# Places of layer 1's input and output weight sections, and the order of the modulation parts, in a two-layer hybrid encoder

### What does this kernel compute?

```python
for l in range(DEPTH):                       # DEPTH = 2
    ada = cond @ w_ada[l] + b_ada[l]         # cond = silu(c)
    shift, scale, gate = jnp.split(ada, 3, axis=-1)
    h = _rms(x) * norm_gain[l]
    h = h * (1.0 + scale[:, None, :]) + shift[:, None, :]
    proj = h @ w_in[l]                       # q 512, k 128, v 128, g_attn 512, u 512, v_gm 512, g_gm 512
    q, k, v, g_attn, u, v_gm, g_gm = jnp.split(proj, splits, axis=-1)
    attn = _windowed_gqa(q, k, v, q_gain[l], k_gain[l], sink[l])   # +-128 tokens, softmax with a sink
    gm = _chunked_gmlp(u, v_gm, w_s[l], b_s[l])                    # u * (w_s @ rms(v_gm) + b_s), chunks of 128
    y = jnp.concatenate([attn * jax.nn.silu(g_attn), gm * jax.nn.silu(g_gm)], axis=-1)
    x = x + gate[:, None, :] * (y @ w_out[l])
```

### What does the change do?

Layer 1's sections rotate: ga goes to the place of layer 0's q, gg to that of ga, u to that of gg, vg to that of u; half 0 of layer 1's Wout goes to the place of layer 0's vg, and half 1 to that of layer 0's half 0. The load of ga moves to the end of step 7, u directly behind gg, vg behind the store of the residual block, and half 0 of Wout to the end of step 8. The first modulation part of a step moves behind the second output product, into another PSUM bank, and the modulation pieces (and in step 4 the load of kv and q) are issued once the next unit's x has landed.

```diff
--- before.py
+++ after.py
@@ -174,6 +174,9 @@
         woff[0, k] = WA[:, 8 * c:8 * (c + n)].rearrange("p (k n) -> p k n", k=8)
         woff[1, k] = woff[0, k]
     at = 0
+    for k, old in (("ga", "q"), ("gg", "ga"), ("u", "gg"), ("vg", "u")):
+        woff[1, k] = woff[0, old]
+    wo = {(0, 0): Wout[:, 0], (0, 1): Wout[:, 1], (1, 0): woff[0, "vg"], (1, 1): Wout[:, 0]}
     for k in ("kv", "q"):
         n = SECS[k][1]
         woff[1, k] = WB[:, at:at + 8 * n].rearrange("p (k n) -> p k n", k=8)
@@ -493,7 +496,7 @@
                 else:
                     pe.wait_ge(s_ygm, 2 * p.g + i + 1)
                     y = yTm[:, c - 4, i * 128:(i + 1) * 128]
-                m = nc.tensor.matmul(o[:], lhsT=y, rhs=Wout[:, hf, c, :],
+                m = nc.tensor.matmul(o[:], lhsT=y, rhs=wo[p.l, hf][:, c, :],
                                      start=(c == 0), stop=(c == 7))
             m.then_inc(s_out, 1)
             drained[bk] = (s_oa, 4 * p.g + 2 * i + hf + 1)
@@ -512,7 +515,6 @@
             score(a, 0, 1, 0)
             out(prev, 1, 0, bB)
             k_proj(kvs[0], bC)
-            ada1(g, 0, bA)
             weigh(a, 0, 0)
             vgm(a, 0, bD)
             score(a, 0, 1, 1)
@@ -522,6 +524,7 @@
             if b:
                 project(b, "q", 0, bB, s_q, s_qn)
             score(a, 1, 0, 0)
+            ada1(g, 0, bD)
             weigh(a, 0, 1)
             v_proj(kvs[0], bC)
             project(a, "u", 1, bD, s_u, s_ug)
@@ -1437,11 +1440,12 @@
         def load_sec(l, k):
             nc.gpsimd.dma_start(out=woff[l, k], in_=w_in[k][l]).then_inc(d_w[k], 16)
 
+        def load_half(l, h):
+            nc.gpsimd.dma_start(out=wo[l, h], in_=w_out[l, h]).then_inc(d_wo[h], 16)
+
         def load_wout(l):
             for h in range(2):
-                if l:
-                    po.wait_ge(s_out, 35 + h)
-                nc.gpsimd.dma_start(out=Wout[:, h], in_=w_out[l, h]).then_inc(d_wo[h], 16)
+                load_half(l, h)
 
         def load_x(n):
             for i in range(2):
@@ -1497,17 +1501,15 @@
             weight(prev, 1)
             if g == 8:
                 po.wait_ge(s_ga, 18)
-                load_sec(1, "ga")
+                load_sec(1, "gg")
                 po.wait_ge(s_gg, 18)
-                load_sec(1, "gg")
+                load_sec(1, "u")
             if g == 9:
-                load_wout(1)
+                po.wait_ge(s_out, 35)
+                load_half(1, 1)
             for n in kvs[:-1]:
                 copy_k(n, 0)
                 copy_k(n, 1)
-            if g == 8:
-                po.wait_ge(s_u, 18)
-                load_sec(1, "u")
             if len(kvs) == 1:
                 copy_k(kvs[0], 0)
                 copy_k(kvs[0], 1)
@@ -1515,10 +1517,10 @@
             if len(kvs) == 2:
                 copy_k(kvs[1], 0)
                 copy_k(kvs[1], 1)
-            if g == 2:
-
+            if g in (2, 3, 4):
+                n = after(prev.unit)
                 for i in range(2):
-                    po.wait_ge(*x_buf(units[6], i)[1:])
+                    po.wait_ge(*x_buf(n, i)[1:])
             if g in (2, 3):
                 for pc in range(4 * g - 4, 4 * g):
                     load_ada1(pc)
@@ -1526,9 +1528,15 @@
                 po.wait_ge(s_ada1, 12)
                 load_sec(1, "kv")
                 load_sec(1, "q")
+            if g == 7:
+                po.wait_ge(s_q, 18)
+                load_sec(1, "ga")
             if g == 8:
+                po.wait_ge(*stored(prev.unit, 1))
+                po.wait_ge(s_u, 18)
+                load_sec(1, "vg")
                 po.wait_ge(s_vg, 18)
-                load_sec(1, "vg")
+                load_half(1, 0)
 
         def opening():
             p0, p1 = pairs[0:2]
```

### What does the profiler show before the change?

How to read it: one execution, slowest core, us unless ns; L and a number is a source line. 1 busy time by engine, 2 the same in 40 slices (tenths; PEclk the granted TensorE clock), 3 DMA queues, 4 the chain that set the end, 5 groups by cost and what they waited for, 6 DMA issues and landing times.

```text
span 652.0 us, 14165 instructions; the slowest of 8 cores (644.0 to 652.0 us)
## 1 busy us (share of the span) xinstructions
PE 593.8 (91%) x4760; PEld 418.5 (64%) x4829; DVE 430.8 (66%) x769; ACT 401.4 (62%) x762; POOL 130.3 (20%) x162
## 2 busy tenths in 40 slices
PE   0158899999999999999999989999999999999996
PEld 0047676576767677676767666767676767767662
DVE  0274465857767585858597856768585959494866
ACT  2123867557757475857676665757575858575661
POOL 6023100402231211111112313020202020212110
PEclk9997999999999999999999999999999999999999
DMA  8999998784699364323346958432314131301002
GB/s 147 207 201 164 202 197 158 141 196 80 145 185 182 82 116 114 106 76 87 82 115 120 209 111 142 150 113 42 113 48 109 50 92 72 95 35 52 20 16 97
DMA packets 45442, 76.05 MB, mean 117 GB/s; under 512 B 30516, under 2 KB 30644, under 8 KB 43452
## 3 DMA queue, kind: packets, MB, share of 16 engines
q0 software_dynamic: 6624, 31.98, 29.7%
q1 hardware_dynamic: 38748, 43.16, 22.9%
HBM read 79.07 MB, written 17.83 MB: 149 GB/s over the span
## 4 chain that ended last, share of the span: by engine, by line
PE 77%; DMA 10%; DVE 4%; issue 3%; ACT 2%; SPq 1%; POOL 0%; another core or an unknown queue 0%; DVEq 0%; ACTq 0%; POOLq 0%
PE ps L416 32%; PE ps L496 16%; PE ps L427 8%; PE ps L463 6%; PE ps L479 6%; DMA sb_xres<-xin 4%; DMA x<-sb_xres 2%; DMA sb_xres<-x 2%; PE ps L385 2%; PE ps L402 2%; DMA sb_WB<-ada 2%; PE ps L440 1%; PE ps L448 1%; PE ps L436 1%; DVE sb_hT L1081 1%
## 5 line engine op out<-in xcount | busy, mean ns | idle before, releaser
L416 PE MATMUL ps<-sb_hT,sb_WA 128*128 128x256 bf16 x1920 | 224.3, 274 | 3.3 <-ACT sb_sg L782 2.0
L416 PEld LDWEIGHTS ps<-sb_hT,sb_WA 128*128 128x128 bf16 x1920 | 187.8, 98 | 30.0 <-issue 4.5
L840 ACT ACTIVATE sb_PT<-ps 128x512 bf16<-128x512 f32 x204 | 115.0, 588 | 19.9 <-PE ps L463 19.6
L1477 POOL COPY sb_Kz<-sb_Kn 64x1536 bf16<-64x1536 bf16 (+1 forms) x40 | 56.5, 1412 | 218.6 <-DVE sb_Kn L1095 216.0
L1489 POOL TENSOR_TENSOR sb_rden<-sb_rden,sb_sg 128x512 f32<-128x512 f32 x34 | 39.2, 1154 | 209.8 <-ACT sb_rden L849 209.4
L463 PE MATMUL ps<-sb_Qz,sb_Kz 128*128 128x256 bf16 x408 | 70.1, 274 | 2.6 <-ACT sb_PT L840 2.4
L496 PE MATMUL ps<-sb_Wout,sb_yTm 128*128 128x512 bf16 x271 | 69.7, 379 | 0.0
L496 PE MATMUL ps<-sb_Wout,sb_yTa 128*128 128x512 bf16 x251 | 66.1, 382 | 2.8 <-DVE sb_yTa L1171 1.5
L427 PE MATMUL ps<-sb_WA,sb_hT 128*128 128x512 bf16 x260 | 63.5, 379 | 0.7
L1183 DVE TENSOR_TENSOR ps<-ps,sb_gate_bc 128x512 f32<-128x512 f32 x68 | 47.1, 693 | 20.5 <-PE ps L496 20.3
L1146 DVE SCALAR_TENSOR_TENSOR sb_Qz<-ps,sb_cols,sb_tq 64x512 bf16<-64x512 f32 x68 | 51.0, 749 | 8.5 <-ACT sb_tq L832 7.6
(11 more groups left out here) (115 smaller groups left out, 729.1 us busy)
## 6 DMA issues: line engine op xcount, KB each, us to landing
x<-sb_xres SPq DMA_DIRECT2D x18, 512.0 KB, 4.4
sb_xres<-x SPq DMA_DIRECT2D x17, 512.0 KB, 4.0
out<-sb_xres SPq DMA_DIRECT2D x16, 512.0 KB, 2.6
sb_WB<-ada POOLq DMA_DIRECT2D x12, 512.0 KB, 11.7
sb_xres<-xin SPq DMA_DIRECT2D x12, 512.0 KB, 6.2
sb_Wout<-w_out POOLq DMA_DIRECT2D x4, 1024.0 KB, 38.2
sb_xres<-xin POOLq DMA_DIRECT2D x6, 512.0 KB, 59.2
sb_Wout<-ada POOLq DMA_DIRECT2D x4, 512.0 KB, 24.9
```

What stands on the lines that cost most here:

```text
L416: m = nc.tensor.matmul(pj[:, jj * 256:(jj + 1) * 256], lhsT=W[:, kc, c0:c0 + 128], rhs=H[:, kc, :], start=(kc == 0), stop=(kc == 7))
L840: nc.scalar.activation(out=PT[kv * 3 + r][:], in_=ps[3 + t % 2][:], func=AF.Exp).then_inc(s_pt, 1)
L1477: nc.gpsimd.tensor_copy(out=Kz[kv][half, :, c:c + n.w], in_=bass.AP(tensor=v.tensor, offset=v.offset, ap=[list(v.ap[0]), [0, 6], list(v.ap ...
```

### What were the times without the change?

| what | before |
|---|---|
| time, median of 3 runs | 649.26 us (648.34 to 650.32) |
| the profiled execution's own time | 653.16 us |
| its spans, cores 0 to 7 | 645.1, 651.0, 652.0, 645.9, 647.3, 646.0, 644.0, 646.5 us |
| their granted TensorE clock | 0.999, 0.990, 0.992, 0.997, 0.997, 1.000, 1.000, 1.000 |
| the page's core | core 2 |
| busy: PE, DVE, ACT, POOL | 91%, 66%, 62%, 20% |
| PE waiting for modulation weights (DMA sb_WB<-ada) | 0.8 us, once |

### What was expected?

TensorE was taken to bound the kernel, so only its pauses could pay: -4.8 - 0.8 = -5.6 us, 652.0 to 646.4 us. With faster timed runs (649.26 us) and a floor, about -3.3 us was taken: 646.0 us, range 643.3 to 649.6.

### What happened to the run time?

The kernel needs nearly the same time, 0.32% less.

The changed kernel took 647.99 us (median of 13 runs, 647.44 to 648.62), the kernel before 650.29 us over the 13 runs beside it, of which the first three had given the 649.26 us at the head of this document. The ratio is 0.9968, with a 95% interval of 0.9959 to 0.9978: faster by 0.32%, or about 2.1 us. The runs also lie closer together: 1.2 us from the lowest to the highest, where the kernel before had 2.0 us in its first three alone.

A forecast was written before the change was run, and what follows sets the result against it.

The forecast's parts named there:

- Step 8: Reload of a residual block crowded by layer 1's u and vg; nearly all of 4.8 us (3.1 pause, 1.7 clock) should go.
- The sum of 5.6 us for core 2, both places together: On the page's core, 4.8 us from step 8 plus 0.8 us from steps 2 to 4, 652.0 to 646.4 us.
- The estimate of 8 to 11 us for the reload: Step 8: the reload meets only the rest of u and vg's beginning, so 8 to 11 us replace 14.97 us.
- Step 3: Second place, given as steps 2 to 4: the later modulation part removes a 0.8 us wait for its weights.
- the floor: Whole kernel: the cores without the pause, at 644.0 to 647.3 us, limit the gain; about -3.3 us was taken.
- The rivals: Steps 7, 8 and bank D: ga meets x loads, Wout slows the reload, projection waits; 651.5 us, slower 0.12.
- The third part of that rival: Step 8: the earlier load of half a Wout still slows the residual block's reload; no separate size, slower 0.12.

### Why was the prediction right about the cause and wrong about the size?

**The main cause.** The time is that of the slowest of 8 cores, and before the change nearly every run had a core that lost time (a span above 648 us in 59 of 67 runs, and in none of 22 runs of the changed kernel): in its two profiles TensorE stood still in step 3 for a 512 KB modulation piece, or in step 8 because ScalarE waited for a residual block that was loaded beside the weights. The change ends both: from a store of a residual block near 157 us to the end, two of eight cores took 494.1 and 494.4 us before and the four cleanest 488.6 to 488.7 us; after the change all eight took 488.7 to 488.8 us. It measured 0.9968 (0.9959 to 0.9978) of the time before; the later modulation part alone measured 0.9993 (0.9978 to 1.0008), the rotation of the weight places alone 1.0000 (0.9985 to 1.0015), and the modulation's later place together with its loads held back until x has landed, without the rotation, 0.9988 (0.9974 to 1.0002). The gains do not add up: with one pause gone, a core with another pause sets the time. With the loads that cause the pauses left out altogether the ratio was 0.9959 (0.9945 to 0.9973), no better than the change within the intervals.

**Step 8 was read right but for one step.** The prediction said that layer 1's u and vg crowd the reload of a residual block, that ScalarE waits for it in its written order, and that ga's earlier and u's earlier load and vg's later one free it. On core 2 the reload had taken 14.97 us and TensorE had idled 3.1 us with an estimated 1.7 us more for its clock; in the changed kernel's profile the reload took 3.5 us on the slowest core and TensorE did not idle there. The sum of 5.6 us for core 2, both places together, was good: the core had lost 494.4 - 488.6 = 5.8 us. One step of it missed: vg was not issued later, but 23.5 us behind the first weight load of step 8 on every core, as before; which of the earlier loads frees the reload was not tried alone. The estimate of 8 to 11 us for the reload was too cautious: at 366 to 369 us GpSimd's queue had nothing under way any more, where it had had 82.7% of the DMA engines.

**Step 3 was named, but mis-sized.** The prediction took 0.8 us for the wait for modulation weights, from core 2, the one core that the profile's page shows. On core 1 the same wait was 2.39 us, and the clock behind it, at 0.59 and 0.72 in two stretches of 5 us, cost 3.1 us more: 5.5 us, which made core 1's span 651.0 us. If the change had ended only the pause of step 8, core 1 would have kept the time at 651.0 + 1.1 = 652.1 us in that execution (1.1 us is what a run's time has over its slowest span). Without the loss core 1 would have ended at 651.0 - 5.5 = 645.5 us, among the other cores.

**The step that failed is the last one,** from a clean core to the time. The prediction took the cores without the pause, at 644.0 to 647.3 us, as the floor, and then 646.0 us, a value from the middle of them. The time is the slowest of these cores plus what the run's own time has over the span, 653.16 - 652.0 = 1.1 us here: 647.3 + 1.1 = 648.4 us. Measured: 647.99 us. All numbers for this stood in the table. (Core 4, at 647.3 us, had itself lost 0.9 us. With each core's losses taken off, the latest would have ended at 646.5 us, and the time would be 647.6 us.) So the gain was forecast at 3.3 us, or 0.50%, and is 0.32%. The 649.26 us it started from was low as well: over 13 runs the kernel before took 650.29 us, and from there the forecast 646.0 us is 4.3 us away, twice the 2.1 us measured.

**What sets the time now** lies ahead of step 3. In the changed kernel's profile, SyncE stores a residual block at these times, on the fastest core (0) and on the slowest (1):

```profile
155.63 0.52 SPq L1606 DMA_DIRECT2D x<-sb_xres  x1
158.41 0.51 SPq L1606 DMA_DIRECT2D x<-sb_xres  x1
```

The cores are 2.8 us apart here and 2.9 us apart at the end (644.3 and 647.2 us). For all cores, the same store and what each takes from there to its end (us):

| core | 0 | 1 | 2 | 3 | 4 | 5 | 6 | 7 |
|---|---|---|---|---|---|---|---|---|
| before: store at | 156.55 | 156.86 | 157.61 | 157.29 | 157.82 | 157.35 | 155.43 | 157.41 |
| before: from there to the end | 488.6 | 494.1 | 494.4 | 488.6 | 489.5 | 488.7 | 488.6 | 489.1 |
| after: store at | 155.63 | 158.41 | 156.50 | 157.46 | 155.85 | 157.20 | 156.59 | 157.37 |
| after: from there to the end | 488.7 | 488.8 | 488.7 | 488.7 | 488.7 | 488.8 | 488.8 | 488.7 |

After the change each core takes 488.7 or 488.8 us, and only the opening still spreads them; the change itself costs a clean core 0.1 to 0.2 us. What spreads them in the opening was not tried.

**A place that the prediction did not name.** It gave no effect to the modulation loads that now wait for x. Without these waits, beside the change in the same set, the kernel took 649.42 instead of 648.73 us, and 6 of 11 runs had a core above 648 us instead of none of 9; in the profile of one of them ScalarE waited 4.1 us for an x block and TensorE 1.8 us behind it. In the two profiles of the kernel before TensorE paused there on none of 16 cores; ScalarE waited on one, core 4, for 2.1 us. So the kernel before is not shown to have this pause: the later modulation part may bring it, and the waits end it.

**The rivals.** That ga's load would meet the x loads of step 7, and that the projection into the modulation's new bank would wait for VectorE's sum, cost nothing that shows. ga's load is issued at 330 to 333 us: between 240 and 340 us TensorE idled 0.01 to 0.02 us on the six cores that had idled 0.00 us, and between 340 and 375 us it idled 0.16 to 0.26 us on them before and after. Between 175 and 240 us, where the modulation has its new bank, it idled 0.00 us on them after the change, and no wait of TensorE for that sum is in the trace. The third part of that rival, that half of Wout would slow the reload, fails as well: it was issued when the reload had landed.

**The clock.** Behind the wait in step 3, eight matmuls of 512 columns took 3.62 us, and 1.89 us elsewhere, 1.9 times as long. The Trainium skill, "TensorE: Matmul & The Clock Gate", section "Part 1: The HAM clock gate (the "warmup" mystery)", names an idle state of the clock at half speed and a busy one at full speed. The trace agrees with a fall from the full level to the half one. The cost is not tied to the length of the wait alone: behind 1.9 us of idling in step 8 (with the modulation part late and its loads behind x, without the rotation) the clock stayed at 1.00, behind 1.85 us of waiting in step 3 (the rotation alone) it fell to a mean of 0.66 over 5 us. In step 3 the wait lies among matmuls of one column.

### What carries over to other kernels?

Where a program runs on several cores, list the pauses of every core, not of the page's, and forecast the time as the slowest core that is left, plus the offset between span and time. Rare pauses on different cores hide each other: mending one of them can measure as nothing (here 0.9993 for the modulation part alone and 1.0000 for the rotation alone), and all together as 0.9968. Whether a part matters is then seen sooner in how many runs have a core above the clean ones (6 of 11 without the waits for x, none of 9 with them) than in the median. A profile tells it core by core: the time from an event behind the opening to the core's end (488.7 us on a clean core here) holds the pauses, and the time up to that event holds the rest.

### What I had not expected of the hardware

The same kernel has a slow core more often in one set of runs than in another. The kernel before had a core above 648 us in 30 of 30, 13 of 21 and 16 of 16 runs, with medians of 651.34, 649.97 and 650.77 us; the changed kernel without the waits for x had none in 12 runs of the second set, with 648.20 us, and 6 in 11 runs of the third, with 649.42 us. The first of these sets ran on another chip than the other two, which shared one. The changed kernel had none in 13 and none in 9, with 647.99 and 648.73 us. How much of this is pauses and how much a later opening is open: in the profiles of the kernel without the waits, the latest core's store near 157 us came at 158.29 us in the second set and at 159.31 us in the third.
